# A hybrid decoder layer on eight cores: three first tiles by quarters, the second norm in three places, the last chain by halves

## The chip, the cores and the metric

The kernel runs on the 8 cores of one Trainium2 chip, the same program on each with its own data. The metric is device time of the slowest core in microseconds. Each core has TensorE (PE, matmul), ScalarE (ACT), VectorE (DVE), GpSimd (POOL) and SyncE (SP), which here only issues loads.

## The reference, cut to what matters

One layer of a decoder, depth 1, with a prompt of 512 tokens and 8 sample tokens:

```python
h = rmsnorm(x, norm1)
z = h @ w_in                      # 2048 x 3848, split among three mixers
# A: chunked gMLP, B: sliding-window attention, C: mLSTM
x = x + concat(A, B, C) @ w_out   # 2048 x 2048
z = rmsnorm(x, norm2) @ w_up      # 2048 x 11264
x = x + (silu(conv(z)_gate) * conv(z)_value) @ w_down   # conv: causal, width 3; 5632 x 2048
```

All weights are float32. The conv has three taps and a bias per channel; silu applies to one half of the channels.

## The kernel before

Each core makes 64 of the prompt's tokens and one sample token (NT = 70 columns with what the conv looks back at). The keys, values and gates of mixer C need all tokens before, so the tiles `ck` and `cv` are computed for all 516 columns (x is 16 chunks of 128 rows by 516), split into 318 "early" ones and 198 "side" ones.

**Units.** The weights come as 178 units of 1 MB, each 128 partitions by 2048 floats: 30 units of w_in in the order of `IN_UNITS` (unit 0 ck0, 1 ck1, 2 cv0, 3 bk, 4 and 5 bq, 6 cv1, ..., 17 cv3), 16 of w_out, and 132 of the FFN, in 22 groups of four for w_up and two for w_down. The last ones are w_up of group 21 (units 168 to 171) and w_down of groups 19, 20 and 21 (172 to 177). Each unit is used by halves of 1024 floats. ScalarE rounds a half to fp32r (`hi_half`, L920, one of six places of `w_hi`), VectorE makes the rest of the float, raw minus rounded, in the raw place itself (`lo_half`, L1225), and TensorE multiplies the rounded half with both parts of the tokens and the rest with the upper part (L549 to L559 for tiles, L574 and L578 where tokens are stationary). A done half counts up `half_used`.

**Places and loads.** A raw unit lands in one of 14 places: five of `ring`, one of `ring_x` (free after the gates), four of `ring_e`, which lie on `h_early` (free after unit 17), three of `ring_h` on `h_side`, and one of `ring_o`. A loop (L328) gives each unit the place that is free first, and SyncE (L471) waits in order on `half_used` and issues. `half_no` (L1628) numbers the halves in the order in which TensorE does them.

**The start.** The x of 16 chunks comes in five pieces (2, 2, 4, 4 and 4 chunks). ScalarE and VectorE make its two parts (`h_upper` L939, `h_lower` L1243), and ScalarE squares four chunks at a time (`squares` L933), which VectorE adds up to one row (`sum_squares` L1238, then L1266 and L1272 to L1274, which says `sq_total`). Units 0 and 1 are loaded in three parts (512, 512 and 1024 columns) and done together by quarters of four chunks in `first_tiles` (L507), so that TensorE works while x arrives. Unit 2 is an ordinary tile. Behind its first half TensorE does the step `norm` (L621: the sum over the partitions), behind its second `gates` (L626). ScalarE then takes the root, VectorE the reciprocal (L1373), and only then can a tile be read out of PSUM (`read` L1281), which frees its banks for the next (`TILE_BEFORE`).

**The order of the steps** is written out by hand in three tables (L415 to L436): for each engine, behind which half of which unit which step stands. All engines work in order, so a step that waits holds back the splits behind it. For the FFN the same is done by `after` (L441): work of group g stands n units behind the last w_up unit of that group. `z_out` takes the group out of PSUM, TensorE turns it, `z_in` takes it in, `conv_start` (ScalarE, L1156) and `conv_taps` (VectorE, L1598) do the conv, then `silu` (L1160), `gate_full` (L1604), `gate_upper` (L1164) and `gate_lower` (L1608). For the last group:

```python
        after(ACT_AFTER, n + 3, "conv_start", g)
        after(DVE_AFTER, n + 3, "conv_taps", g)
        after(ACT_AFTER, n + 4 - last, "silu", g)
        after(DVE_AFTER, n + 4 - last, "gate_full", g)
        after(ACT_AFTER, n + 5 - last, "gate_upper", g)
        after(DVE_AFTER, n + 5 - last, "gate_lower", g)
```

so `conv_start` and `silu` both stand behind unit 174 and ahead of 175.

**The second norm** stands behind unit 48 (the third of w_up, U_FFN + 2): VectorE sums four squares to the mean (L1584, L1585), waits for ScalarE's root (`root2` L1170) and takes the reciprocal (L1587). `z_out` of group 0 is the first that needs it.

Of the kernel before, what the change touches and what calls it, by code (L numbers as in the profile page):

```python
# [22 lines left out]
ACT = mybir.ActivationFunctionType  # L23
# [40 lines left out]
TILE_BANK = {("ck", 0): 0, ("ck", 1): 2, ("cv", 0): 4, ("bk", 0): 2, ("cv", 1): 0, ("cv", 2): 4,  # L64
             ("bv", 0): 0, ("cv", 3): 2, ("av", 0): 0, ("av", 1): 2, ("av", 2): 0, ("av", 3): 2}
TILE_BEFORE = {("bk", 0): ("ck", 1), ("cv", 1): ("ck", 0), ("cv", 2): ("cv", 0), ("bv", 0): ("cv", 1),
# [14 lines left out]
SPLITS = 6  # L81
CQ_COLS = 256
UNIT = KC * P
HALF = UNIT // 2
COLS = 512
# [33 lines left out]
def hybrid_layer(nc, io):  # L119
# [201 lines left out]
    EARLY_DONE, SIDE_DONE, GATES_DONE, OWN_DONE = done(IN_UNITS.index(("cv", 3))), half_no(22, 0), half_no(3, 0) + 1, half_no(U_OUT, 0)  # L321
    unit_in = [s(f"unit_in{i}") for i in range(len(raw_places))]
    PARTS = [(0, COLS), (COLS, HALF), (HALF, UNIT)]
    first_in_part = [[s(f"first_part{n}{part}") for part in range(3)] for n in range(2)]
# [3 lines left out]
    for n in range(UNITS):  # L328
        i = min(range(len(raw_places)), key=lambda place: (free_after[place], place))
        place_of.append(i)  # L330
        load_no.append(sum(place == i for place in place_of[2:]))
        load_after.append(free_after[i])
        free_after[i] = half_no(n, 1) + 1
# [11 lines left out]
    def split_no(n, half):  # L345

        return half_no(n, half) + 1 - 4
# [67 lines left out]
    PE_STEPS = {(2, 0): ["norm"], (2, 1): ["gates"], (5, 1): ["rs_turn", "k_norm"], (10, 0): ["rows_out"],  # L415
# [5 lines left out]
    ACT_STEPS = {(5, 0): ["norm"], (5, 1): ["gates"], (6, 1): ["k_square"], (8, 0): ["gates_log", "k_root"], (9, 0): ["gates_exp"],  # L421
# [6 lines left out]
    DVE_STEPS = {(5, 0): ["norm", "read_ck0", "read_ck1", "read_cv0"], (6, 0): ["read_bk0", "gates"], (7, 1): ["rs_tok"],  # L428
# [22 lines left out]
    after(DVE_AFTER, U_FFN + 2, "norm2", 0)  # L451
    after(ACT_AFTER, U_FFN + 2, "root2", 0)
    for g in range(NG):


        n = U_FFN + unit_of("up", g, 3) + (1 if 0 < g < NG - 1 else 0)
        last = 1 if g == NG - 1 else 0
# [47 lines left out]
    @block.tensor  # L505
    def _(pe):
        def first_tiles():  # L507

            for q in range(4):
                half = q // 2  # L510
                for u in range(2):
                    upper, lower = split_at(u, half)
                    part = 2 * min(q, 2) + u + 1
# [76 lines left out]
        def row_unit(u):  # L590

            g, q = row_part(u)
            if q == 0:

                pe.wait_ge(s("tile_read"), (read_no("ck", 1), read_no("cv", 1), read_no("cv", 1), read_no("cv", 3))[g])
# [217 lines left out]
        pe.wait_ge(s("first_in"), 16)  # L813
        for u in range(1, U_OUT):
            if IN_UNITS[u][0] == "cq":
                cq_unit(u)
            elif is_row_group(u):
                row_unit(u)
            elif u > 1:
                tile(u)  # L820
            for name in PE_STEPS.get((u, 1), ()):
                step(name)
# [86 lines left out]
    def _(act):  # L909
# [18 lines left out]
        def hi(n):  # L928

            hi_half(n, 0)  # L930
            hi_half(n, 1)

# [17 lines left out]
        hi_first(1, 0)  # L950
        squares(0)
# [263 lines left out]
    def _(dve):  # L1215
# [11 lines left out]
        def lo(n):  # L1227

            lo_half(n, 0)
            lo_half(n, 1)  # L1230

        def lo_first(u, part):
            a, b = PARTS[part]
            upper = split_at(u, a // HALF)[0][:, a % HALF:a % HALF + b - a]
            dve.wait_ge(s("first_hi"), 2 * part + u + 1)
# [21 lines left out]
        lo_first(1, 0)  # L1257
        h_lower(2)
        lo_first(0, 1)
        lo_first(1, 1)  # L1260
        sum_squares(0)
        h_lower(3)
        lo_first(0, 2)
        lo_first(1, 2)
# [3 lines left out]
        lo_half(2, 0)  # L1268
# [6 lines left out]
        lo_half(2, 1)  # L1275

# [305 lines left out]
        def norm2(_):  # L1582
            dve.wait_ge(s("x_squared"), NC4)
            link(nc.vector.tensor_reduce(out=small[:, 4:5], in_=small[:, 0:4], axis=AX_X, op=ADD))  # L1584
            ts(small[:, 5:6], small[:, 4:5], 1.0 / D, EPS, MULT, ADD).then_inc(s("mean2"), 1)  # L1585
            dve.wait_ge(s("norm2_rooted"), 1)
# [25 lines left out]
        work = {"add_mixed": add_mixed, "h2_full": h2_full, "h2_lower": h2_lower, "norm2": norm2,  # L1612
                "conv_taps": conv_taps, "gate_full": gate_full, "gate_lower": gate_lower}
        for n in range(U_OUT, UNITS + AFTER):
            if U_OUT + 6 <= n < UNITS:
                lo(n)
            for name, g in DVE_AFTER.get(n, ()):
                work[name](g)
# [9 lines left out]
def half_no(n, half):  # L1628

    return n + 2 * half if n < 2 else 2 * n + half  # L1630
# [205 lines left out]
```

## Time and profile before

| | us |
|---|---|
| median of 3 runs | 644.57 (644.14 to 646.26) |
| the profiled run | 645.34 |
| its slowest core's span (core 6) | 643.9 |
| spans of the eight cores | 636.3 to 643.9 |
| PE busy | 613.2 (95%) |
| DVE busy | 561.3 (87%) |
| ACT busy | 485.9 (75%) |
| POOL busy | 23.4 (4%) |
| DMA | 196.15 MB, mean 305 GB/s |

The page's parts are the busy times, the span in 40 slices, the queues, the chain of waits that ended last, the costliest groups of instructions, and the DMA issues. Times in a timeline are from the start of the core's own span. A busy PE is not PE at its peak: matmuls are pipelined, and their durations overlap, so the pace of TensorE is read from the starts.

### The profile page before, as it was taken

The page shows a single profiled execution, that of the slowest core. Times are in us where ns is not written, and L with a number is a line of the kernel's source. Part 1 is how long each engine was busy: PE and PEld are TensorE (multiplying, and loading weights), DVE is VectorE, ACT ScalarE, POOL GpSimd, SP SyncE. Part 2 cuts the span into 40 slices and gives each one's busy share as a digit, 9 for nine tenths or more (in the row PEclk, how much of TensorE's full clock was granted, in tenths as well). Part 3 has the DMA queues.
Part 4 walks back from the last instruction along what each step waited for, and adds up shares of the span by engine and source line. Part 5 has one row for each costly group of instructions (what it writes and reads, how often), then busy time and mean ns, then how long its engine had stood idle before and what let it go on. Part 6 is the DMA issues. An engine that isn't in the chain of part 4 may idle for free.

```text
span 643.9 us, 11033 instructions; the slowest of 8 cores (636.3 to 643.9 us)
## 1 busy us (share of the span) xinstructions
PE 613.2 (95%) x3157; PEld 417.1 (65%) x3157; DVE 561.3 (87%) x820; ACT 485.9 (75%) x697; POOL 23.4 (4%) x52
## 2 busy tenths in 40 slices
PE   2999999999999999889999999999999999999996
PEld 2997989689966666446666666666666666555553
DVE  2888887968898979799999999999999998888896
ACT  4962674647489867798888888888888888777873
POOL 0000000000000000000000000000000000010010
PEclk9999998999999999899999999999999999999998
DMA  8982684739999999999999999999999999999982
GB/s 200 348 288 97 233 262 154 235 135 313 334 344 346 325 340 338 345 364 333 342 346 345 340 330 337 349 345 337 341 333 341 348 340 345 332 345 341 344 296 75
DMA packets 28756, 196.15 MB, mean 305 GB/s; under 512 B 3501, under 2 KB 3765, under 8 KB 5589
## 3 DMA queue, kind: packets, MB, share of 16 engines
q1 hardware_dynamic: 27156, 191.81, 87.5%
q10 hardware_dynamic: 1543, 3.65, 1.8%
q8 instruction: 28, 0.46, 0.3%
q14 instruction: 29, 0.24, 0.2%
HBM read 194.14 MB, written 1.30 MB: 304 GB/s over the span
## 4 chain that ended last, share of the span: by engine, by line
PE 74%; DMA 13%; SPq 4%; DVE 3%; ACT 3%; issue 2%; DVEq 0%; POOL 0%; ACTq 0%; POOLq 0%
PE ps L574 35%; PE ps L578 18%; DMA ring_o<-units 6%; DMA ring_e<-units 5%; PE ps L552 4%; SPq L476 3%; PE ps L549 3%; PE ps L559 2%; PE ps L520 2%; DMA x<-x 2%; PE ps L557 1%; ACT w_hi L920 1%; PE ps L522 1%; PE ps L526 1%; DVE low_ring L1225 1%
## 5 line engine op out<-in xcount | busy, mean ns | idle before, releaser
L1225 DVE TENSOR_TENSOR low_ring<-ring,w_hi 128x1024 fp32r<-128x1024 f32 x148 | 174.5, 1218 | 13.9 <-ACT w_hi L920 13.3
L920 ACT ACTIVATE w_hi<-ring 128x1024 fp32r<-128x1024 f32 x148 | 149.6, 1050 | 37.7 <-PE ps L559 19.3
L574 PE MATMUL ps<-w_hi,h_hi 128*70 128x512 f32 x352 | 139.3, 396 | 2.3 <-ACT w_hi L920 2.3
L574 PE MATMUL ps<-w_hi,h_lo 128*70 128x512 f32 x352 | 138.9, 395 | 0.0
L1225 DVE TENSOR_TENSOR low_ring_e<-ring_e,w_hi 128x1024 fp32r<-128x1024 f32 x90 | 105.8, 1220 | 10.4 <-ACT w_hi L920 10.2
L920 ACT ACTIVATE w_hi<-ring_e 128x1024 fp32r<-128x1024 f32 x90 | 90.6, 1050 | 13.2 <-PE ps L578 5.1
L1225 DVE TENSOR_TENSOR low_ring_h<-ring_h,w_hi 128x1024 fp32r<-128x1024 f32 x66 | 77.6, 1219 | 5.9 <-ACT w_hi L920 5.8
L574 PE MATMUL ps<-w_hi,gate_hi 128*70 128x512 f32 x176 | 70.8, 402 | 4.5 <-DVE gate_lo L1610 2.3
L574 PEld LDWEIGHTS ps<-w_hi,h_hi 128*70 128x70 f32 x352 | 49.3, 140 | 34.7 <-issue 3.3
L574 PEld LDWEIGHTS ps<-w_hi,h_lo 128*70 128x70 f32 x352 | 49.3, 140 | 32.2 <-issue 0.6
L574 PE MATMUL ps<-w_hi,gate_lo 128*70 128x512 f32 x176 | 69.7, 396 | 0.0
L920 ACT ACTIVATE w_hi<-ring_h 128x1024 fp32r<-128x1024 f32 x66 | 65.6, 1047 | 3.9 <-DMA ring_h<-units 3.9
L552 PE MATMUL ps<-h_side,w_hi 128*128 128x396 f32 x160 | 42.5, 350 | 0.0
L1598 DVE SCALAR_TENSOR_TENSOR conv<-zp,param,conv 128x68 f32<-128x68 f32 x176 | 39.0, 283 | 2.3
L578 PE MATMUL ps<-low_ring,h_hi 128*70 128x512 f32 x128 | 40.4, 397 | 0.0
L574 PEld LDWEIGHTS ps<-w_hi,gate_hi 128*70 128x70 f32 x176 | 24.8, 141 | 20.3 <-issue 6.5
L920 ACT ACTIVATE w_hi<-ring_x 128x1024 fp32r<-128x1024 f32 x28 | 28.4, 1050 | 11.2 <-PE ps L559 7.1
L1225 DVE TENSOR_TENSOR low_ring_x<-ring_x,w_hi 128x1024 fp32r<-128x1024 f32 x28 | 33.1, 1218 | 1.8 <-ACT w_hi L920 1.8
L574 PEld LDWEIGHTS ps<-w_hi,gate_lo 128*70 128x70 f32 x176 | 24.9, 142 | 14.3 <-issue 0.6
L1137 ACT ACTIVATE z_tok<-ps,small 70x512 f32<-70x512 f32 x22 | 15.0, 681 | 22.1 <-PE ps L578 22.1
L1156 ACT ACTIVATE conv<-zp,param 128x68 f32<-128x68 f32 x88 | 31.6, 431 | 0.0
L1208 POOL COPY zp<-param 128x8 f32<-128x8 f32 x22 | 14.9, 679 | 455.0 <-ACT zp L1146 455.0
(322 smaller groups left out, 1026.8 us busy)
## 6 DMA issues: line engine op xcount, KB each, us to landing
ring<-units SPq DMA_DIRECT2D x74, 1024.0 KB, 16.9
ring_e<-units SPq DMA_DIRECT2D x45, 1024.0 KB, 18.7
ring_h<-units SPq DMA_DIRECT2D x33, 1024.0 KB, 21.1
ring_x<-units SPq DMA_DIRECT2D x14, 1024.0 KB, 16.6
ring_o<-units SPq DMA_DIRECT2D x10, 1024.0 KB, 22.0
x<-x SPq DMA_DIRECT2D x3, 1032.0 KB, 14.3
param<-param ACTq DMA_DIRECT2D x1, 1187.0 KB, 11.0
x<-x SPq DMA_DIRECT2D x2, 516.0 KB, 8.1
```

The lines of the kernel that those rows point to most:

```text
L476: sp.dma_start(raw(u), io["units"][u]).then_inc(unit_in[place_of[u]], 16)
L520: pe.matmul(ps[:, bank(u), 0:S0], w, h_early[:, k, i, :], start=(k == 0 and i == 0), stop=False, skip_group_check=True)
L549: pe.matmul(ps[:, bank(u), 0:S0], w, h_early[:, k, part, :], start=(k == 0 and part == 0), stop=False, skip_group_check=True)
L552: pe.matmul(side_out(u)[:, 0:2 * NS], w, h_side[:, k, :, :], start=(k == 0), stop=False, skip_group_check=True)
L574: pe.matmul(to, tokens(k, part), upper[:, i * cols:(i + 1) * cols], start=(start and part == 0), stop=False, skip_group_check=True)
L578: mm = pe.matmul(to, tokens(k, 0), lower[:, i * cols:(i + 1) * cols], start=False, stop=stop, skip_group_check=True)
L920: nc.scalar.activation(split_at(n, half)[0], raw(n)[:, half * HALF:(half + 1) * HALF], ACT.Copy).then_inc(s("w_hi"), 1)
L1137: nc.scalar.activation(z_tok[:, g % 2, :], ps[0:NT, g % 2, :], ACT.Copy, scale=small[:, 6:7]).then_inc(s("z_tok"), 1)
L1156: nc.scalar.activation(conv[:, g % 2, i, b, :], zp[:, g % 2, i, b, HALO:NT], ACT.Identity, scale=taps[:, GJ * g + b, i, 2:3], bias=taps[:, ...
L1208: nc.gpsimd.tensor_copy(z[:, :, :, QN:QN + 2], conv_state[:, GJ * g:GJ * g + GJ, :, :].rearrange("p b i w -> p i b w"))\
L1225: tt(lower, raw(n)[:, half * HALF:(half + 1) * HALF], upper.bitcast(F32), SUB).then_inc(s("w_lo"), 1)
L1598: o = stt(out=c, in0=zp[:, g % 2, i, b, w:w + ND], scalar=taps[:, GJ * g + b, i, w:w + 1], in1=c, op0=MULT, op1=ADD)
```

## The change

Four things move.

First, the first three units (`FIRST_UNITS = 3`) are loaded in parts and done together by quarters. ck0 and ck1 swap their banks. The step `norm` goes from behind the first half of unit 2 to ahead of the last quarter of the three tiles, and `first`, which holds its operand, is waited for there. `gates` goes from behind unit 2 to behind unit 3. ScalarE's `norm` goes from (5, 0) to (3, 0), its copy for the gates from (5, 1) to (6, 1); VectorE's `norm` goes from (5, 0) to (3, 0) and the three reads that stood with it to (3, 1) and (4, 1).

Second, the second norm is split: the mean behind unit 48, the root and the reciprocal behind unit 49.

Third, behind the root ScalarE runs a Silu on one column, whose result nothing reads.

Fourth, in the last group `silu` goes behind unit 175, `gate_full` between the two halves of 175, `gate_upper` between the two halves of 176, and `gate_lower` behind 175.

```diff
-TILE_BANK = {("ck", 0): 0, ("ck", 1): 2, ("cv", 0): 4, ("bk", 0): 2, ...
-TILE_BEFORE = {("bk", 0): ("ck", 1), ("cv", 1): ("ck", 0), ...
+TILE_BANK = {("ck", 0): 2, ("ck", 1): 0, ("cv", 0): 4, ("bk", 0): 2, ...
+TILE_BEFORE = {("bk", 0): ("ck", 0), ("cv", 1): ("ck", 1), ...
+FIRST_UNITS = 3
...
-    ..., GATES_DONE, ... = ..., half_no(3, 0) + 1, ...
+    ..., GATES_DONE, ... = ..., half_no(4, 0) + 1, ...
...
-    PE_STEPS = {(2, 0): ["norm"], (2, 1): ["gates"], (5, 1): ["rs_turn", "k_norm"], ...
+    PE_STEPS = {(3, 1): ["gates"], (5, 1): ["rs_turn", "k_norm"], ...
-    ACT_STEPS = {(5, 0): ["norm"], (5, 1): ["gates"], (6, 1): ["k_square"], ...
+    ACT_STEPS = {(3, 0): ["norm"], (6, 1): ["gates", "k_square"], ...
-    DVE_STEPS = {(5, 0): ["norm", "read_ck0", "read_ck1", "read_cv0"], (6, 0): ["read_bk0", "gates"], ...
+    DVE_STEPS = {(3, 0): ["norm"], (3, 1): ["read_ck0", "read_ck1"], (4, 1): ["read_cv0"], (6, 0): ["read_bk0", "gates"], ...
-    after(DVE_AFTER, U_FFN + 2, "norm2", 0)
-    after(ACT_AFTER, U_FFN + 2, "root2", 0)
+    after(DVE_AFTER, U_FFN + 2, "mean2", 0)
+    after(ACT_AFTER, U_FFN + 3, "root2", 0)
+    after(DVE_AFTER, U_FFN + 3, "norm2", 0)
...
-        after(ACT_AFTER, n + 4 - last, "silu", g)
...
+        if g < NG - 1:
+            after(ACT_AFTER, n + 4, "silu", g)
...
+    ACT_MID = {UNITS - 2: "gate_upper"}
+    DVE_MID = {UNITS - 3: "gate_full"}
+    after(ACT_AFTER, UNITS - 3, "silu", NG - 1)
+    after(DVE_AFTER, UNITS - 3, "gate_lower", NG - 1)
...
         load_part(1, 0, COLS)
+        load_part(2, 0, COLS)
         load_x(2)
-        load_part(0, COLS, HALF)
-        load_part(1, COLS, HALF)
+        for u in range(FIRST_UNITS):
+            load_part(u, COLS, HALF)
         load_x(3)
-        load_part(0, HALF, UNIT)
-        load_part(1, HALF, UNIT)
+        for u in range(FIRST_UNITS):
+            load_part(u, HALF, UNIT)
         load_x(4)
         sp.dma_start(first[:], io["first"]).then_inc(s("first_in"), 16)
-        for u in range(2, U_OUT + 8):
+        for u in range(FIRST_UNITS, U_OUT + 8):
             load(u)
...
             for q in range(4):
                 half = q // 2
-                for u in range(2):
+                if q == 3:
+                    pe.wait_ge(s("first_in"), 16)
+                    step("norm")
+                for u in range(FIRST_UNITS):
...
-                pe.wait_ge(s("tile_read"), (read_no("ck", 1), ...
+                pe.wait_ge(s("tile_read"), (read_no("ck", 0), ...
...
         hi_first(1, 0)
+        hi_first(2, 0)
         squares(0)
...
-        hi_first(0, 1)
-        hi_first(1, 1)
+        for u in range(FIRST_UNITS):
+            hi_first(u, 1)
         h_upper(3)
-        hi_first(0, 2)
-        hi_first(1, 2)
+        for u in range(FIRST_UNITS):
+            hi_first(u, 2)
         squares(1)
         h_upper(4)
-        hi_half(2, 0)
         squares(2)
         squares(3)
-        hi_half(2, 1)
...
+            nc.scalar.activation(sq_junk[:, 0:1], small[:, 0:1], ACT.Silu)
...
-                hi(n)
+                hi_half(n, 0)
+                if n in ACT_MID:
+                    work[ACT_MID[n]](NG - 1)
+                hi_half(n, 1)
...
 def half_no(n, half):
 
-    return n + 2 * half if n < 2 else 2 * n + half
+    return n + FIRST_UNITS * half if n < FIRST_UNITS else 2 * n + half
```

VectorE's side (`lo_first`, `lo_half`, `DVE_MID`) is changed in the same way as ScalarE's.

## Rows read from the trace of the kernel before

**Rows 1.** the page's slices, each digit a fortieth of core 6's span

```profile
DMA  8982684739999999999999999999999999999982
```

**Rows 2.** the cores: span, granted TensorE clock

```profile
core 6: 643.9 us, clock 0.992
core 7: 638.5 us, clock 0.994
```

**Rows 3.** windows of core 6: busy (count) by engine, PEclk, DMA share, GB/s

```profile
20.00:30.00 10.00, 10.00 (x71) 10.00 (x70) 9.25 (x16) 8.43 (x15) 0.00 (x0) 1.00 1.03 381
98.00:100.00 2.00, 2.00 (x9) 2.00 (x8) 2.00 (x5) 0.00 (x0) 0.00 (x0) 0.50 0.00 0
140.00:150.00 10.00, 10.00 (x76) 9.33 (x75) 6.43 (x11) 2.56 (x3) 2.06 (x1) 1.00 0.44 145
```

**Rows 4.** timeline of SyncE, 30 to 150 us: start, us, what

```profile
143.64 3.35 SPq L476 DMA_DIRECT2D ring_e<-units  x4
```

**Rows 5.** waits of ScalarE, 560 to 644 us: total, times, longest

```profile
ACT w_hi L920 <- DMA ring<-units: 4.2, 5, 1.1
```

**Rows 6.** timeline of TensorE, first tiles, norm and gates, core 6

```profile
21.46 0.47 PE L520 MATMUL ps<-h_early,w_hi 128*128 128x318 f32 x2
...
24.38 0.48 PE L520 MATMUL ps<-h_early,w_hi 128*128 128x318 f32 x2
...
45.57 1.05 PE L624 MATMUL ps<-sq,first 128*128 128x258 f32 x4
46.27 0.65 PE L549 MATMUL ps<-h_early,w_hi 128*128 128x318 f32 x2
...
52.39 3.69 PE L633 MATMUL ps<-x,w_gate 128*32 128x258 f32 x64
```

**Rows 7.** timelines of ScalarE and VectorE, 20 to 45 us, core 6

```profile
22.18 0.56 ACT L943 ACTIVATE h_early<-x,scale 128x318 fp32r<-128x318 f32 x1 [1.55 <-DMA x<-x]
...
23.19 0.55 DVE L1248 SCALAR_TENSOR_TENSOR h_early<-x,scale,h_early 128x318 fp32r<-128x318 f32 x1 [0.27 <-ACT h_side L944]
...
26.55 2.36 DVE L1236 TENSOR_TENSOR low_ring<-ring,w_hi 128x1024 fp32r<-128x1024 f32 x2
...
38.82 1.24 DVE L1241 TENSOR_TENSOR sq<-sq 128x1032 f32<-128x1032 f32 x1 [0.61 <-ACT sq L937]
...
42.90 0.69 DVE L1274 TENSOR_TENSOR sq<-sq 128x516 f32<-128x516 f32 x1
```

**Rows 8.** timeline of TensorE at the second norm, core 6, then core 5

```profile
261.29 0.58 PE L574 MATMUL ps<-w_hi,h_hi 128*70 128x512 f32 x1 [2.27 <-ACT w_hi L920]
...
260.97 0.42 PE L574 MATMUL ps<-w_hi,h_hi 128*70 128x512 f32 x1 [2.30 <-ACT w_hi L920]
```

**Rows 9.** windows of core 6, then core 5, 262 to 264 us

```profile
262.00:264.00 2.00, 2.00 (x6) 1.09 (x5) 2.00 (x3) 1.99 (x3) 0.00 (x0) 0.50 0.99 348
...
262.00:264.00 2.00, 1.78 (x9) 1.08 (x9) 2.00 (x3) 1.68 (x2) 0.00 (x0) 1.00 0.99 340
```

**Rows 10.** waits of TensorE on core 7, 0 to 60 us

```profile
PE ps L520 <- DVE h_side L1249: 2.0, 1, 2.0
```

**Rows 11.** timelines of ScalarE, VectorE and TensorE, last chain, core 6

```profile
622.91 2.01 ACT L920 ACTIVATE w_hi<-ring_h 128x1024 fp32r<-128x1024 f32 x2 [0.26 <-DMA ring_h<-units]
624.82 1.44 ACT L1156 ACTIVATE conv<-zp,param 128x68 f32<-128x68 f32 x4
...
628.55 1.99 ACT L920 ACTIVATE w_hi<-ring 128x1024 fp32r<-128x1024 f32 x2
...
626.35 1.88 DVE L1598 SCALAR_TENSOR_TENSOR conv<-zp,param,conv 128x68 f32<-128x68 f32 x8
...
629.73 0.42 PE L574 MATMUL ps<-w_hi,gate_hi 128*70 128x512 f32 x1 [2.17 <-ACT w_hi L920]
...
639.19 0.62 PE L578 MATMUL ps<-low_ring_e,gate_hi 128*70 128x512 f32 x2
```

**Rows 12.** window of core 6, 629 to 630 us

```profile
629.00:630.00 1.00, 0.27 (x2) 0.20 (x3) 0.35 (x2) 1.00 (x2) 0.00 (x0) 1.00 0.10 41
```

More of the change, by code:

```diff
@@ L319, in hybrid_layer @@
     hi_places = [w_hi[:, i, :] for i in range(SPLITS)]
-    EARLY_DONE, SIDE_DONE, GATES_DONE, OWN_DONE = done(IN_UNITS.index(("cv", 3))), half_no(22, 0), half_no(3, 0) + 1, half_no(U_OUT, 0)
+    EARLY_DONE, SIDE_DONE, GATES_DONE, OWN_DONE = done(IN_UNITS.index(("cv", 3))), half_no(22, 0), half_no(4, 0) + 1, half_no(U_OUT, 0)
     unit_in = [s(f"unit_in{i}") for i in range(len(raw_places))]
     PARTS = [(0, COLS), (COLS, HALF), (HALF, UNIT)]
-    first_in_part = [[s(f"first_part{n}{part}") for part in range(3)] for n in range(2)]
+    first_in_part = [[s(f"first_part{n}{part}") for part in range(3)] for n in range(FIRST_UNITS)]
     free_after = [0] * RAW + [EARLY_DONE] * RAW_E + [SIDE_DONE] * RAW_H + [GATES_DONE, OWN_DONE]
@@ L330, in hybrid_layer @@
         place_of.append(i)
-        load_no.append(sum(place == i for place in place_of[2:]))
+        load_no.append(sum(place == i for place in place_of[FIRST_UNITS:]))
         load_after.append(free_after[i])
@@ L345, in split_no @@
     def split_no(n, half):
-        return half_no(n, half) + 1 - 4
+        return half_no(n, half) + 1 - 2 * FIRST_UNITS
     def is_row_group(u):
@@ L409, in store @@
         eng.dma_start(dst, src).then_inc(s("stored"), 16)
-    PE_STEPS = {(2, 0): ["norm"], (2, 1): ["gates"], (5, 1): ["rs_turn", "k_norm"], (10, 0): ["rows_out"],
+    PE_STEPS = {(3, 1): ["gates"], (5, 1): ["rs_turn", "k_norm"], (10, 0): ["rows_out"],
                 (10, 1): ["keys", "group0"], (12, 1): ["cq_turn", "scores0"], (13, 1): ["c_scores"], (15, 1): ["v_own"],
@@ L420, in hybrid_layer @@
                 (31, 1): ["v_mix"]}
-    ACT_STEPS = {(5, 0): ["norm"], (5, 1): ["gates"], (6, 1): ["k_square"], (8, 0): ["gates_log", "k_root"], (9, 0): ["gates_exp"],
+    ACT_STEPS = {(3, 0): ["norm"], (6, 1): ["gates", "k_square"], (8, 0): ["gates_log", "k_root"], (9, 0): ["gates_exp"],
                  (11, 0): ["group0"], (12, 1): ["q_root0"], (13, 0): ["decays", "bias"], (14, 0): ["cq_tok"], (16, 1): ["scores0"],
@@ L427, in hybrid_layer @@
                  (35, 0): ["mix_a"]}
-    DVE_STEPS = {(5, 0): ["norm", "read_ck0", "read_ck1", "read_cv0"], (6, 0): ["read_bk0", "gates"], (7, 1): ["rs_tok"],
+    DVE_STEPS = {(3, 0): ["norm"], (3, 1): ["read_ck0", "read_ck1"], (4, 1): ["read_cv0"], (6, 0): ["read_bk0", "gates"], (7, 1): ["rs_tok"],
                  (8, 0): ["gate_rows", "k_norm"], (11, 0): ["read_cv1", "g_scale", "q_sum0"], (12, 0): ["q_scale0", "rows_out"],
@@ L461, in hybrid_layer @@
         after(DVE_AFTER, n + 3, "conv_taps", g)
-        after(ACT_AFTER, n + 4 - last, "silu", g)
-        after(DVE_AFTER, n + 4 - last, "gate_full", g)
-        after(ACT_AFTER, n + 5 - last, "gate_upper", g)
-        after(DVE_AFTER, n + 5 - last, "gate_lower", g)
+        if g < NG - 1:
+            after(ACT_AFTER, n + 4, "silu", g)
+            after(DVE_AFTER, n + 4, "gate_full", g)
+            after(ACT_AFTER, n + 5, "gate_upper", g)
+            after(DVE_AFTER, n + 5, "gate_lower", g)
+    ACT_MID = {UNITS - 2: "gate_upper"}
+    DVE_MID = {UNITS - 3: "gate_full"}
+    after(ACT_AFTER, UNITS - 3, "silu", NG - 1)
+    after(DVE_AFTER, UNITS - 3, "gate_lower", NG - 1)
     block = ctx.enter_context(nc.Block())
@@ L812, in _ @@
         first_tiles()
-        pe.wait_ge(s("first_in"), 16)
-        for u in range(1, U_OUT):
+        for u in range(FIRST_UNITS, U_OUT):
             if IN_UNITS[u][0] == "cq":
@@ L818, in _ @@
                 row_unit(u)
-            elif u > 1:
+            else:
                 tile(u)
@@ L1234, in lo_first @@
             upper = split_at(u, a // HALF)[0][:, a % HALF:a % HALF + b - a]
-            dve.wait_ge(s("first_hi"), 2 * part + u + 1)
+            dve.wait_ge(s("first_hi"), FIRST_UNITS * part + u + 1)
             tt(raw_places[place_of[u]][1][:, a:b], raw(u)[:, a:b], upper.bitcast(F32), SUB).then_inc(s("first_lo"), 1)
@@ L1257, in _ @@
         lo_first(1, 0)
+        lo_first(2, 0)
         h_lower(2)
-        lo_first(0, 1)
-        lo_first(1, 1)
+        for u in range(FIRST_UNITS):
+            lo_first(u, 1)
         sum_squares(0)
         h_lower(3)
-        lo_first(0, 2)
-        lo_first(1, 2)
+        for u in range(FIRST_UNITS):
+            lo_first(u, 2)
         sum_squares(1)
@@ L1267, in _ @@
         h_lower(4)
-        lo_half(2, 0)
         sum_squares(2)
@@ L1610, in gate_lower @@
             tt(gate_lo[:, g % 2, :, :], gate[:, g % 2, :, :], gate_hi[:, g % 2, :, :].bitcast(F32), SUB).then_inc(s("gate_lo"), 1)
-        work = {"add_mixed": add_mixed, "h2_full": h2_full, "h2_lower": h2_lower, "norm2": norm2,
+        work = {"add_mixed": add_mixed, "h2_full": h2_full, "h2_lower": h2_lower, "mean2": mean2, "norm2": norm2,
                 "conv_taps": conv_taps, "gate_full": gate_full, "gate_lower": gate_lower}
@@ L1615, in _ @@
             if U_OUT + 6 <= n < UNITS:
-                lo(n)
+                lo_half(n, 0)
+                if n in DVE_MID:
+                    work[DVE_MID[n]](NG - 1)
+                lo_half(n, 1)
             for name, g in DVE_AFTER.get(n, ()):
```

19 lines of the change are left out of this document (6 added, 13 removed).

## The prediction

> **What bounds the kernel now.** I read the page's slices first. The DMA digits stand at 9 from the tenth slice (145 us) to the last but two [rows 1], while the digits before them run from 2 to 9. So the span has two parts. The per-core view [rows 2] gives the core that matters: 6 is the last, at 643.9 us, and core 7 ends 5.4 us earlier. The windows of core 6 [rows 3] show the end of the first part: a DMA share of 0.44 from 140 to 150 us, though the engines can do 1.03, as from 20 to 30 us. What happens at that border stands in SyncE's timeline [rows 4]: at 143.64 us the four places of ring_e are handed out, because unit 17, the last wide tile, is done with h_early. From there to the last load the 16 DMA engines are full. And late in the kernel ScalarE waits for transfers: the first of five such rows shows 4.2 us for ring alone between 560 and 644 us [rows 5].
>
> So: before 143.6 us TensorE sets the pace (its unit 17 releases the stream), then about 155 units stream at whatever the DMA engines give, and behind the last landings lies a tail that TensorE, ScalarE and VectorE set. The time moves by (a) the shift of unit 17, (b) the shift of the tail, and not by what TensorE gains in the middle.
>
> **The change, part by part** (on core 6; sums are against its span of 643.9 us).
>
> *First three tiles.* One tile-quarter costs TensorE 24.38 - 21.46 = 2.92 us [rows 6]. The third tile's first quarter starts where the second tile's next quarter started, at 24.38 - 2.92 = 21.46, and six more quarters follow, so TensorE is at the last quarter at 21.46 + 7 x 2.92 = 41.9 us. There it now waits for the norm's sum. When is that ready? SyncE issues two 256 KB pieces more ahead of the fourth x piece, which ScalarE took up at 22.18 [rows 7]. At 381 GB/s [rows 3] they put it at about 23.6. The fifth x piece has 1 MB more ahead of it (2.8 us); ScalarE is done with the fourth's work, h_upper 3.2, three splits 2.9 and a square 1.8, at 31.5, by when it should be there. VectorE started h_lower 1.0 us behind the x piece (23.19 [rows 7]): now 24.6. Then come its four pairs, 3.2 us by the start of the splits behind them at 26.55, three splits of 1.18 (2.36 for two [rows 7]; 3.5), to 31.3; the second sum of squares, which waits for ScalarE's square at 31.5, and its pair to 34.2; h_lower 3.2 to 37.4; one sum 1.2 to 38.6; then the stretch from the last sum's start to the end of L1274, in this trace 43.59 - 38.82 = 4.8 [rows 7]: 43.5 us, where it stood before. What the third tile's loads cost this chain is paid back by the two halves of unit 2 that leave it.
>
> So TensorE, which came to the norm at 45.57 us with the sum waiting for it, now comes 1.6 us before it. Norm 0.7 (46.27 - 45.57 [rows 6]) and three quarters 8.8: the three tiles and the norm are done at 43.6 + 0.7 + 8.8 = 53.1 us. Before, the same work ended at 52.39, when the gates began [rows 6]. **The start loses 0.7 us.** Bounds: if the sum came at 41.9, it would gain 0.9; if x landed 2 us later than I have it, it would lose 2.7.
>
> *What moves with it.* `first` must be there at 41.9, not 45.6: it landed 19.9 us behind its issue, and with 1 MB more ahead this is about 33 us, no wait. The loads of units 5, 6 and 8 are released at done halves 4, 5 and 8 and not 3, 4 and 7; the first of them goes out at about 47. TensorE needs unit 5 only behind the gates at 66, so 0. Unit 3 needs bank 2 read: behind the sum stand on VectorE two splits, the reciprocal and read_ck0, some 8.2 us, so 51.7, and TensorE is there at 53.1. The gates behind unit 3 keep their work and their wait for ScalarE's copy, so they move but cost the same. POOL waits on the norm only for two memsets; ScalarE's three DMAs of w_gate and rows move by 0.6 us. All 0.
>
> *Second norm.* Split in three, with the Silu table loaded early, it removes up to 2.27 us of TensorE's wait at 261 us and the half clock behind it [rows 8, 9]. Cover: the stream, which is full there. TensorE comes to its next wait for a landing earlier and waits longer: 0. If that cover were gone it would be worth 2.3 us plus 1.7 us of half clock.
>
> *Last chain.* The last four units now. ScalarE makes the last conv_start at 624.82, VectorE the taps 626.35 to 628.2, and silu stands in front of unit 175's split, so it starts only at 628.55 and TensorE sits idle 2.17 us [rows 11]. Then its clock drops and unit 175 takes 4.4 instead of 2.8 us. Now silu is behind the splits: ScalarE splits 175 from 626.25 to 628.2; TensorE starts at 627.45, waits for VectorE's lower half (taps to 628.2, 1.2 for the half) until 629.4, so 1.1 us; gate_full is in between; second half 630.9, unit 175 ends 631.3. gate_upper comes at 629.8, gate_lower at 631.1; unit 176 starts at 631.3, waits 0.1 and ends 634.2, unit 177 at 637.0. Before, the last matmul ended at 639.8 [rows 11]. **The tail gains 2.7 us.** This asks for landings: the loads end at 630 us (0.10 of the engines are busy in the microsecond before [rows 12]), and unit 174 was waited for until 622.9 [rows 11]; three more units at even steps give about 625.3, 627.6 and 630.0, and the splits would need them at 626.3, 628.6 and 631.1. So no new wait, with 1 us to spare. Low end: if they bind, the tail gains what the half clock alone cost, 4.4 - 2.8 = 1.6. High end: if VectorE's half came in time, all of it, 2.2 + 1.6 = 3.8. I take 2.7, since both engines' order there is in the tables.
>
> **Sum:** +0.7 - 2.7 = **-2.0 us** on core 6: 641.9. The profiled run reads 645.34 around that span; the median of the three runs is 644.57, and I take the shift from there: **642.6 us**.
>
> **The clock.** It is the term that I can't place. On core 6 a pause of 2.27 us was followed by a granted clock of 0.50; on core 5 one of 2.30 us at the same instruction by 1.00 [rows 8, 9]. So equal pauses cost 0 or about 1.7 us, and core 6 also loses it at 98 us, behind the short matmuls of rows_out (0.50 [rows 3]), which may come out either way again. The new wait of 1.6 us is shorter than either pause. The Trainium skill (TensorE: Matmul & The Clock Gate, What's actually happening) says that the chip looks at activity on a schedule of its own that doesn't start with the kernel; by that rule the new wait is a draw on every core, and the trace's two like pauses with unlike ends agree with it.
>
> **Rivals.**
> - *The new wait takes the clock.* The new 1.6 us pause drops the clock on one of the last cores, or on an early one. Core 7 had 2.0 us of waiting for x among the first tiles [rows 10] and would now wait nearer 3 us for the same sum, so it can lose 2 us and the clock, and come level with core 6. +1.6: 644.2. For: the pauses above. Against: they were longer. 0.22.
> - *The last landings bind, or the start loses 2 us:* the tail gives 1.6 only (643.7), or VectorE's chain ends 2 us late without costing the clock (644.6). For: 1 us to spare at the landings. Against: no landing is waited for there now. 0.11.
> - *The clock is kept behind rows_out on the last cores:* -1.6 more, 641.0. For: it hangs on nothing that the kernel sets. Against: every last core must be lucky. 0.12.
> - *The middle counts.* TensorE, not the stream, sets the end, and the second norm's 4.0 us arrive: 638.6. Against: the DMA digits and ScalarE's waits [rows 1, 5]. 0.05. The Trainium skill (Perfetto Trace Analysis, Optimizing DMA Performance, Optimization Strategies) says to free the matmul engine wherever it idles for other engines; by that rule this part pays. The full DMA slices in the middle say that it doesn't.
> - *Slower than before: the sum of squares is late.* The fifth x piece lands behind all three tiles' second pieces. If it comes at 35 rather than 31 us, h_lower starts at 36, the sum is ready at 47, TensorE waits 5 us and the clock is gone: the start loses 4.2 + 1.6 = 5.8, less 2.7: 647.7. It decides from a loss of 2.7 us on, that is a sum ready at 45.5. For: one microsecond of x counts in full. Against: 381 GB/s in this stretch. 0.06.
> - My forecast, 642.6 with a range of its own of 641.8 to 643.4: 0.44.
>
> **The numbers.** A measurement can tell about 0.3%, 1.9 us, from no change; the bound is at 642.65, so my forecast lies on it. Faster by over 0.3%: half of the forecast (0.22) and the two cases below it (0.17): 0.39. Slower: the last rival and the edge of the first: 0.07. Within: the rest, 0.54. The range leaves out the middle's case and the upper part of the slow one: 640.8 to 645.2.
>
> **What would show it.** Right: TensorE idle once between 41 and 44 us, released by VectorE's last sum, gates at about 58 us; ring_e issued at about 144.3; DMA digits as before; TensorE without its two pauses at 261 and 280 and yet in waits for landings from 500 us on; at the end one pause of about 1 us, released by VectorE's split, and no half clock. Wrong: no wait at the norm; the first ring_e issue more than 1 us off; a tail, from the last conv_start to the last matmul, above 13 us (15.0 before, 12.2 forecast); or an end that moves by more than the sum of the start's and the tail's shifts, which would say that the middle counts.

## The result and the profile after

The changed kernel takes **647.9 us** (median of 5 runs) against 645.2 us for the kernel before (5 runs, 644.1 to 646.3): ratio 1.0042, 95% interval 1.0025 to 1.0058. One of its five runs took 662.9 us, with two cores at a granted clock of 0.948, and is left out of the ratio. The change is slower by 2.7 us where 2.0 us less was forecast, and 2.7 us above the upper end of the range. In its profiled run (648.76 us) core 4 ends last; [rows 2] has the same view of before.

The cores of the changed kernel:

```profile
core 0: 645.8 us, clock 0.989
core 1: 636.9 us, clock 0.997
...
core 4: 647.2 us, clock 0.989
```

The DMA slices of its page, against [rows 1]:

```profile
DMA  8956664757999999999999999999999999999992
```

They are full from the eleventh slice on, where before it was from the tenth; what differs lies ahead of that. SyncE's timeline on core 4 answers to [rows 4]: the first loads into ring_e go out 3.5 us later than on core 6 of before (the view ends inside the group, so it counts three of the four).

```profile
147.14 2.78 SPq L483 DMA_DIRECT2D ring_e<-units  x3
```

On the mean of the eight cores this issue moved from 141.8 to 146.1 us, +4.3. From there to the last conv_start the mean went from 479.6 to 480.2 us, +0.6, and from the last conv_start to the start of the last matmul from 14.1 to 11.8 us, -2.3. Together that is +2.6; the mean span moved by +2.7. So **the loss is made in the first 147 us, and the tail's gain arrives.**

TensorE's timeline shows where; first core 4, then core 1, at the norm and the gates (in brackets: idle time before, and who ended it), against [rows 6]. The row at 62.41 is cut by the end of its view, so of the gates' matmuls it counts 12:

```profile
46.13 2.06 PE L635 MATMUL ps<-sq,first 128*128 128x258 f32 x4 [8.93 <-DVE sq L1278]
62.41 0.86 PE L644 MATMUL ps<-x,w_gate 128*32 128x258 f32 x12
...
42.25 1.11 PE L635 MATMUL ps<-sq,first 128*128 128x258 f32 x4 [0.43 <-DVE sq L1278]
56.81 3.70 PE L644 MATMUL ps<-x,w_gate 128*32 128x258 f32 x64
```

Core 4 stands at the norm for 8.93 us, cores 0, 3 and 7 for 7.2 to 8.8, cores 2, 5 and 6 for 2.2 to 3.1, core 1 for 0.43. From the norm to the gates core 1 takes 14.56 us and core 4 16.28. The windows of core 4 say why (us, busy and count of PE, PEld, DVE, ACT, POOL, granted clock, DMA share, GB/s):

```profile
44.00:48.00 4.00, 1.87 (x5) 1.52 (x6) 3.62 (x4) 0.00 (x0) 0.00 (x0) 0.50 0.00 0
48.00:52.00 4.00, 4.00 (x23) 3.99 (x22) 2.92 (x1) 2.59 (x4) 0.16 (x2) 0.77 0.02 4
```

The clock comes back from 0.50 (1.2 GHz) only behind 48 us. All seven cores that waited 2.2 us or more take 16.1 to 16.8 us for that stretch, 1.5 to 2.2 more than core 1.

Why is the sum late? ScalarE on core 4, against [rows 7]:

```profile
26.83 1.06 ACT L936 ACTIVATE w_hi<-ring 128x1024 fp32r<-128x1024 f32 x1 [0.66 <-DMA ring<-units]
29.92 1.06 ACT L936 ACTIVATE w_hi<-ring 128x1024 fp32r<-128x1024 f32 x1 [2.03 <-DMA ring<-units]
31.16 1.06 ACT L936 ACTIVATE w_hi<-ring 128x1024 fp32r<-128x1024 f32 x1 [0.19 <-DMA ring<-units]
32.13 1.91 ACT L942 ACTIVATE sq<-x 128x2064 f32<-128x2064 f32 x1
```

It waits for the three third parts in turn, and behind them stand the second square, the work on the fifth x piece and two more squares. The pieces come slowly here. Windows from 0 to 28 us: cores 4 and 5 of the kernel before,

```profile
0.00:28.00 28.00, 18.80 (x110) 18.67 (x111) 16.71 (x32) 19.90 (x36) 0.21 (x4) 1.00 0.89 266
...
0.00:28.00 28.00, 15.78 (x88) 15.34 (x89) 15.24 (x31) 18.09 (x33) 0.21 (x4) 1.00 0.89 265
```

cores 4 and 5 of the changed one,

```profile
0.00:28.00 28.00, 19.21 (x120) 19.05 (x120) 14.81 (x32) 17.50 (x33) 0.21 (x4) 1.00 0.90 232
...
0.00:28.00 28.00, 15.35 (x87) 14.91 (x88) 14.84 (x32) 18.44 (x35) 0.21 (x4) 1.00 0.91 272
```

and the part from 12 to 28 us of the changed one:

```profile
12.00:28.00 16.00, 16.00 (x111) 15.96 (x109) 10.33 (x22) 11.29 (x22) 0.00 (x0) 1.00 0.97 261
...
12.00:28.00 16.00, 15.35 (x87) 14.91 (x88) 13.28 (x29) 14.82 (x29) 0.00 (x0) 1.00 1.03 355
```

From 12 to 28 us the 16 DMA engines are busy on both cores, but core 4 gets 261 GB/s and core 5 355. It is so in every pair (0 and 1, 2 and 3, 4 and 5, 6 and 7): one core gets 261 to 292, the other 340 to 355. Before, it was 277 to 281 and 332 to 343, with the same four, 0, 3, 4 and 7, at the lower rate. By itself that window misleads, because these four had got more ahead of it: from 4 to 8 us of the changed kernel they have 243 to 263 GB/s and the others 83 to 117. What counts is the sum. From 0 to 28 us all eight cores had 262 to 271 GB/s before, so none had fallen behind; now cores 0, 3, 4 and 7 have 231 to 245 and the others 270 to 276. **The shortfall came with the new order of the loads.**

These four are the cores that now wait over 7 us, and for two reasons. Their sum is late, and their first pieces come early, so TensorE is ahead: on these four it is at the last quarter at 37.2 to 39.6 us, on the others at 40.9 to 41.8. The sum that the prediction followed, core 6's, came at 44.6 us, only 1.1 late.

The tail, against [rows 11]: ScalarE, then TensorE on core 4.

```profile
630.73 1.43 ACT L1160 ACTIVATE conv<-zp,param 128x68 f32<-128x68 f32 x4
...
635.41 0.64 PE L589 MATMUL ps<-low_ring,gate_hi 128*70 128x512 f32 x2 [0.64 <-DVE low_ring L1234]
...
642.40 0.62 PE L589 MATMUL ps<-low_ring_e,gate_hi 128*70 128x512 f32 x2
```

One pause of 0.64 us, ended by VectorE's split, and 12.3 us from the last conv_start to the end of the last matmul, where it was 15.0.

### The profile page after: what moved, and what is told of

Read it like the earlier page. It is cut to its first block, busy times and chain, and to the rows that moved or that the text cites. A ratio compares the mean times of both kernels' runs of the same rounds, so it can differ in the third digit from the quotient of the medians.

```text
span 647.2 us, 11044 instructions; the slowest of 8 cores (636.9 to 647.2 us)
## 1 busy us (share of the span) xinstructions
PE 611.4 (94%) x3157; PEld 414.7 (64%) x3157; DVE 561.2 (87%) x821; ACT 486.7 (75%) x699; POOL 23.8 (4%) x52
## 4 chain that ended last, share of the span: by engine, by line
PE 70%; DMA 14%; DVE 5%; ACT 4%; issue 3%; SPq 3%; DVEq 0%; ACTq 0%
PE ps L585 35%; PE ps L589 18%; DMA ring_h<-units 5%; DMA ring_o<-units 5%; PE ps L563 4%; DMA ring<-units 3%; PE ps L570 2%; SPq L483 2%; PE ps L560 2%; ACT w_hi L930 1%; DVE low_ring L1234 1%; PE ps L568 1%; SPq L490 1%; PE ps L893 1%; DVE conv L1602 1%
## 5 line engine op out<-in xcount | busy, mean ns | idle before, releaser
L1234 DVE TENSOR_TENSOR low_ring<-ring,w_hi 128x1024 fp32r<-128x1024 f32 x146 | 172.2, 1217 | 9.9 <-ACT w_hi L930 9.0
L930 ACT ACTIVATE w_hi<-ring 128x1024 fp32r<-128x1024 f32 x146 | 147.8, 1050 | 38.1 <-DMA ring<-units 13.8
L563 PE MATMUL ps<-h_side,w_hi 128*128 128x396 f32 x144 | 36.2, 346 | 0.0
L531 PE MATMUL ps<-h_early,w_hi 128*128 128x318 f32 x96 | 24.4, 339 | 8.8 <-ACT w_hi L936 8.8
## 6 DMA issues: line engine op xcount, KB each, us to landing
ring<-units SPq DMA_DIRECT2D x73, 1024.0 KB, 16.1
```

The source lines that it names most:

```text
L531: pe.matmul(ps[:, bank(u), 0:S0], w, h_early[:, k, i, :], start=(k == 0 and i == 0), stop=False, skip_group_check=True)
L563: pe.matmul(side_out(u)[:, 0:2 * NS], w, h_side[:, k, :, :], start=(k == 0), stop=False, skip_group_check=True)
L930: nc.scalar.activation(split_at(n, half)[0], raw(n)[:, half * HALF:(half + 1) * HALF], ACT.Copy).then_inc(s("w_hi"), 1)
L1234: tt(lower, raw(n)[:, half * HALF:(half + 1) * HALF], upper.bitcast(F32), SUB).then_inc(s("w_lo"), 1)
```

## The experiments

They ran on three other chips. The kernel before takes 664.5 us on the first, where six of the eight cores have a mean granted clock of 0.93 to 0.94 and only cores 0 and 1 have 0.99, and 652.3 and 652.0 us on the other two (0.99 on all). Each ratio is to the kernel before on the same chip, with its 95% interval. Where a mean over cores is given, it is over all timed runs but one of 712.7 us of the kernel before.

**First chip: which part costs what.** `start_only` has `FIRST_UNITS = 3` with its steps and banks, and of the rest nothing:

```diff
+    after(DVE_AFTER, U_FFN + 2, "norm2", 0)
+    after(ACT_AFTER, U_FFN + 2, "root2", 0)
...
+        last = 1 if g == NG - 1 else 0
+        after(ACT_AFTER, n + 4 - last, "silu", g)
```

> Only the first part of the change: three first tiles by quarters, the norm ahead of their last quarter, the gates behind unit 3; the second norm and the last chain as before. Theory (the sum of squares is late and TensorE waits at the norm on most cores): the changed kernel lost 2.7 us although its last chain is some 2.7 us shorter, so this part alone should lose about 5.4 us, 650.6 us, ratio 1.008. TensorE waits for the sum 3 to 9 us on the cores that end last and shows half clock behind it. Rival (the loss comes from the last chain or the second norm, the start costs only the 0.7 us of the prediction): within 1 us of the kernel before, 646. Rival (the stream takes up what the start loses, as it took up pauses of the middle): 645 to 647 with long waits at the norm all the same.

Measured: 669.3 us, ratio **1.0083 (1.0040 to 1.0127)**, 4.8 us between the medians; on cores 0 and 1 +3.4 us. Seven cores wait 2.5 to 7.8 us for the sum, core 6 2.3, and ring_e goes out at 142.9 to 150.3 us. Core 7, its last:

```profile
46.70 2.06 PE L629 MATMUL ps<-sq,first 128*128 128x258 f32 x4 [7.81 <-DVE sq L1268]
```

The loss sits in the start, as expected, a little less than worked out.

`tail_only` is the kernel before with the last chain's four places alone (`silu` and `gate_lo` behind unit 175, `gate_full` and `gate_upper` by halves).

> Only the last chain by halves; everything else as before. Theory: the tail from the last conv_start to the last matmul falls from 15.0 to 12.2 us, the time by 2 to 2.7 us, ratio 0.996 to 0.997. Rival (the last landings bind, or the tail was paid for by the start): less than 1 us, ratio 0.999 to 1.000.

Measured: 662.2 us, ratio 0.9975 (0.9912 to 1.0039). The interval takes in no change; the mean over all cores fell by 1.8 us (654.7 to 652.8, each within 0.2), on cores 0 and 1 by 2.4. The gain is there, at the lower end of what was expected.

`tail_norm2` adds the second norm:

```diff
-    after(DVE_AFTER, U_FFN + 2, "norm2", 0)
-    after(ACT_AFTER, U_FFN + 2, "root2", 0)
+    after(DVE_AFTER, U_FFN + 2, "mean2", 0)
+    after(ACT_AFTER, U_FFN + 3, "root2", 0)
+    after(DVE_AFTER, U_FFN + 3, "norm2", 0)
...
+            nc.scalar.activation(sq_junk[:, 0:1], small[:, 0:1], ACT.Silu)
```

> The last chain by halves and the second norm in three places, with the start as before. Theory (the second norm's pause is hidden by the full stream): same as the last chain alone within 0.5 us, ratio 0.996 to 0.997, and no pauses at 261 and 280 us. Rival (the middle counts): 2 to 4 us less than the last chain alone, ratio 0.990 to 0.993.

Measured: 659.3 us, ratio **0.9931 (0.9902 to 0.9960)**. Both theories are right, each on its cores. Against tail_only the mean of cores 0 and 1 moves by +0.3 us (638.4 and 638.7, each within 0.4), that of the six others by **-2.5** (657.6 and 655.2, within 0.3). How much of the 2.5 is the pause and how much the half clock behind it, these runs don't separate: the mean granted clock of the six is also higher by up to 0.003. Windows of tail_only on core 0, then on core 3, show the difference:

```profile
400.00:500.00 100.00, 100.00 (x452) 60.92 (x451) 94.69 (x132) 85.53 (x119) 3.72 (x10) 1.00 1.00 340
...
400.00:500.00 100.00, 100.00 (x421) 60.96 (x420) 89.72 (x124) 80.42 (x110) 2.65 (x10) 0.90 1.00 340
```

At a granted clock of 0.90 ScalarE on core 3 waits for no landing at all between 290 and 600 us; what it waits for longest is TensorE. Its waits for TensorE are the longest on core 0 too, but there it also waits for landings, the longest of these groups being

```profile
ACT w_hi L925 <- DMA ring<-units: 3.7, 5, 1.0
```

So where the clock is whole the stream hides the second norm's pause, and where it is at 0.90 TensorE sets the pace of the middle and the pause counts.

`norm_third_gates` is the changed kernel with the norm ahead of the last quarter of the third tile alone, and the gates behind the three tiles:

```diff
-                if q == 3:
-                    pe.wait_ge(s("first_in"), 16)
-                    step("norm")
                 for u in range(FIRST_UNITS):
+                    if q == 3 and u == FIRST_UNITS - 1:
+                        pe.wait_ge(s("first_in"), 16)
+                        step("norm")
...
         first_tiles()
+        step("gates")
```

> The changed kernel with the norm one place later, ahead of the last quarter of the third tile only (5.8 us later in TensorE's order), and the gates right behind the three tiles, as they stood before. Loads, splits and squares are as in the changed kernel. Theory (the wait for the sum is the loss): TensorE comes to the norm at about 43 to 47.5 us instead of 37 to 42, so the wait falls by 5.8 us, to at most 3 us on the cores that had 9 and to nothing on the others; the gates start at 50 to 53 us, the first ring_e load goes out at 140 to 144 us, and with the shorter tail the time is 641.5 to 643 us, ratio 0.995 to 0.997. Rival (the later landings of x and units slow the start in themselves, whatever the norm waits for): no better than 647, ring_e at 146 to 148.

Measured: 661.0 us, ratio 0.9956 (0.9930 to 0.9983). The norm is waited for on four cores, 1.4 to 1.7 us, the gates start at 49.9 to 51.7 us, ring_e goes out at 141.5 to 145.2 us. If parts add up, the changed kernel would take 664.5 + 4.8 - 5.2 = 664.1 us here, so moving the wait 5.8 us down TensorE's order, and the gates ahead of unit 3 with it, gives back about 3 of the 4.8 us. It stays 1.7 us above tail_norm2: three tiles by quarters bring nothing even so. A new wait takes 1.3 us of it, TensorE's waits on core 7:

```profile
PE ps L635 <- DVE sq L1279: 1.4, 1, 1.4
PE ps L669 <- DVE gates L1385: 1.3, 1, 1.3
```

**Second chip: why the sum is late.** `order_only` is start_only with another order on ScalarE, and VectorE's to match:

```diff
         h_upper(3)
-        for u in range(FIRST_UNITS):
-            hi_first(u, 2)
         squares(1)
+        hi_first(0, 2)
+        hi_first(1, 2)
         h_upper(4)
         squares(2)
         squares(3)
+        hi_first(2, 2)
```

> The start of the change alone (as start_only), loads as there, but on ScalarE and VectorE the second square and its sums stand ahead of the splits of the third parts, and the third tile's last split behind the fourth square. Theory A (the sum is late because ScalarE waits in its order for weight pieces ahead of the square and of the fifth x piece): the last sum of squares starts 2 to 3 us earlier on the cores that had it at 45 to 46.5 us, no core later than 44; TensorE's wait at the norm falls from 3 to 8 us to 1 to 5; the time is 2 us below start_only's 5 us loss, ratio to before about 1.004. Theory B (the x piece itself lands too late): the last sum stays at 43 to 46.5, ratio about 1.008.

Measured: 657.3 us, ratio 1.0076 (1.0049 to 1.0103). Theory A falls: the last sum starts at 45.1 to 49.5 us, later than in start_only, which ran on the first chip (42.8 to 46.4). On core 1 ScalarE now waits for the fifth x piece itself:

```profile
36.30 0.56 ACT L942 ACTIVATE h_early<-x,scale 128x318 fp32r<-128x318 f32 x1 [3.65 <-DMA x<-x]
```

The wait at the norm is nearly gone (at most 1.9 us), but on that core TensorE waits 6.1 us for a split of a third part instead. Whatever ScalarE takes first, the other is late.

`x_ahead_start` is order_only with one load more moved:

```diff
         load_part(1, HALF, UNIT)
         load_x(4)
+        load_part(2, HALF, UNIT)
```

> As order_only, and the fifth x piece is loaded ahead of the third tile's last 512 KB. Theory A: another 1 us at most, since that is what 512 KB takes of the DMA engines; ratio about 1.003. Theory B: this one moves the last sum to 41 to 43 us, as before the change, and ratio 1.003 to 1.004, where order_only alone stays at 1.008. In both, TensorE still waits 1 to 4 us on cores where it is at the last quarter at 37 to 39 us.

Measured: 656.3 us, ratio 1.0053 (1.0032 to 1.0073). The last sum splits in two: 42.0 to 43.5 us on cores 1, 2, 4 and 6, 46.7 to 47.3 on the other of each pair. The first four are where Theory B has them; on the late ones the wait has moved to the third parts (6.4 us on core 7), and the two cores that end last, 0 and 7, are among them. So B holds on half of the cores only. (The expectation's 1 us for 512 KB is too low: at 340 GB/s it is 1.5.)

`loads3` takes the kernel before and loads unit 2 in three parts at the places of the change:

```diff
         load_part(1, 0, COLS)
+        sp.dma_start(raw(2)[:, 0:COLS], ...)
...
         load_part(1, COLS, HALF)
+        sp.dma_start(raw(2)[:, COLS:HALF], ...)
...
         load_part(1, HALF, UNIT)
+        sp.dma_start(raw(2)[:, HALF:UNIT], ...)
         load_x(4)
```

> The kernel before with one thing of the change: unit 2 is loaded in three parts at the places in the queue that the change gives it (256 KB ahead of the third x piece, 256 KB ahead of the fourth, 512 KB ahead of the fifth). Two instructions of SyncE more, the engines' order as before. Theory B (landings): the last sum starts 2 to 4 us later than before's 40.5 to 42.9 us, at 43 to 46, and TensorE, which comes to the norm at 42.7 to 45.6, waits 1 to 2 us there; ratio 1.001 to 1.004. Theory A (order of the engines): the last sum moves by 1 to 2 us, at most to 44.5, no wait at the norm, ratio 0.999 to 1.001.

Measured: 656.4 us, ratio **1.0061 (1.0042 to 1.0080)**: the order of the loads alone costs 4 us, more than either theory had. From 0 to 28 us cores 0, 2, 4 and 7 have 212 to 227 GB/s here and the others 264 to 270, as in the changed kernel. The last sum starts at 44.3 to 44.9 us on cores 1, 3, 5 and 6 and at 46.5 to 47.9 on 0, 2, 4 and 7, again one of each pair. But TensorE doesn't wait at the norm; on core 4 it waited before, for a third part (3.3 us) and for x (1.6), and comes to the norm at 51.8 us.

```profile
30.46 0.54 PE L523 MATMUL ps<-h_early,w_hi 128*128 128x318 f32 x2 [3.32 <-ACT w_hi L929]
38.19 0.53 PE L523 MATMUL ps<-h_early,w_hi 128*128 128x318 f32 x2 [1.64 <-DVE h_side L1253]
51.83 1.05 PE L627 MATMUL ps<-sq,first 128*128 128x258 f32 x4
```

`tail_norm2_b` is tail_norm2 again.

> The last chain by halves and the second norm in three places, the start as before, once more. Theory (both hidden or not as the clock has it): on cores at a granted clock of 0.99 it is 2 to 2.7 us below the kernel before, all of it from the last chain, ratio 0.996; if the chip gives its cores 0.93 again, TensorE and not the stream sets the middle, and the second norm's 1.8 us come on top, ratio 0.993. Rival: no more than the last chain's 2 us in either case.

Measured: 650.2 us, ratio **0.9969 (0.9950 to 0.9988)**, as worked out for whole clocks.

**Third chip: the wait by itself, and two attempts at a better start.** `late_sum` has the loads and the order of before, and VectorE busy with nothing ahead of the last sums:

```diff
         sum_squares(3)
+        for _ in range(4):
+            link(tt(sq_2[:, 2:4, :], sq_2[:, 2:4, :], sq_2[:, 2:4, :], ADD))
```

> The kernel before with nothing of the change, but VectorE makes four additions of 1.2 us (1.4 with the gap between linked ones) on a buffer that nothing reads, right ahead of the last sums of the squares. The loads are as before. The sum is ready 5.6 us later, at 47 to 49 us, and TensorE, which comes to the norm at 42.7 to 45.6 us, waits some 3 to 4 us there. Theory (a wait for the sum ahead of unit 18's loads counts in full, with the half clock behind it): 3.3 to 5.5 us slower, ratio 1.005 to 1.0085, ring_e issued 3 to 6 us later. Rival (the stream behind takes it up): under 1 us, ratio below 1.0015.

Measured: 657.3 us, ratio **1.0075 (1.0047 to 1.0103)**, 4.9 us by the ratio. TensorE waits 2.4 to 4.7 us, and ring_e goes out at 146.3 to 149.6 us. Core 0, the norm and the gates:

```profile
51.07 2.06 PE L624 MATMUL ps<-sq,first 128*128 128x258 f32 x4 [4.22 <-DVE sq L1276]
60.10 3.26 PE L633 MATMUL ps<-x,w_gate 128*32 128x258 f32 x56
```

That is 9.0 us between them, where before had 6.8 [rows 6]. TensorE waits for nothing in between, and its granted clock is 0.50 from 50 to 54 us, so these 2.2 us are the half clock's. A wait at this place counts in full and more. The loads stand as before, and from 0 to 28 us the eight cores have 255 to 262 GB/s: no core falls behind.

`three_rs` is norm_third_gates with

```diff
-    PE_STEPS = {(5, 1): ["rs_turn", "k_norm"], ...
+    PE_STEPS = {(6, 1): ["rs_turn", "k_norm"], ...
```

> As norm_third_gates (three tiles by quarters, norm ahead of the third tile's last quarter, gates right behind, last chain and second norm as changed), and the turn of the norm's root with the key norm's sums stands behind unit 6, not unit 5, which takes away the 1.3 us for which TensorE waited there. Theory: ring_e goes out at 140.5 to 144 us, as with the start of before; the time is that of tail_norm2 within 1 us. Rival (three tiles by quarters still pay once nothing waits): 1 to 2 us below tail_norm2.

Measured: 658.7 us, ratio 1.0101 (1.0078 to 1.0124). A miss: VectorE stands 7.3 us at rs_tok, which waits for that turn, and TensorE waits for VectorE's splits behind it (TensorE's waits, core 1):

```profile
PE ps L589 <- DVE low_ring_x L1235: 7.3, 1, 7.3
```

It took a wait of 1.3 us away and put one of 7.3 in its place.

`three_rs_x` adds to it the order and the load of x_ahead_start.

> As three_rs, with the fifth x piece loaded ahead of the third tile's last 512 KB and the second square ahead of the third parts' splits. Theory (the landings of x and of the third parts on the later core of a pair hold TensorE up, not the norm alone): the norm is never waited for, but the third parts are split 2 us later, so the last cores gain nothing: within 1 us of three_rs. Rival (landings of x alone counted): 1 to 2 us below three_rs.

Measured: 663.1 us, ratio 1.0171 (1.0148 to 1.0195). It has the same 7.3 us. The norm is nowhere waited for, and on four cores, one of each pair, TensorE comes to it at 53.1 to 54.0 us, held by the third parts; on the others at 46.6 to 47.8. Not within 1 us of three_rs, but 4.4 above.

`tail_norm2_c` is tail_norm2 once more.

> The last chain by halves and the second norm in three places, the start as before: the measure for the two kernels above on the same chip. Ratio 0.993 to 0.997, by the granted clock that the chip gives.

Measured: 651.0 us, ratio 0.9975 (0.9952 to 0.9998). On all three chips this version is below the kernel before, and on the first below every kernel with the new start. It is the one to keep.

## Why the prediction was wrong

**The failed step is the landing of the pieces in the first term** ("At 381 GB/s they put it at about 23.6", "by when it should be there"), together with TensorE's arrival at 41.9 us: both were read off core 6 and taken for all. On core 6 they nearly held: the fourth x piece was taken up at 22.3 us (forecast 23.6), the fifth at 32.6 (31.5), TensorE reached the last quarter at 44.63 - 3.12 = 41.5 (41.9), the sum came at 44.6 (43.5). On core 4 the sum came at 46.1, 2.6 us late, and TensorE was there at 46.13 - 8.93 = 37.2, 4.7 us early: 1.6 + 2.6 + 4.7 = 8.9 us of wait. There the third parts of the units held ScalarE up before x could: it waited 2.9 us for them (on core 6 0.57 us) and took up the fifth x piece at 33.95 us without a wait. In order_only, where ScalarE came to that piece sooner, the piece was late too.

The rate of the kernel before was no warning, since up to 28 us its eight cores had received the same within 3%; it was the rate of another order of loads. What that trace did show is that the cores differ. TensorE came to the norm at 43.3 us on core 4, 2.3 us ahead of core 6, and ScalarE of core 4 already waited 2.04 us for a third part. That core had time to spare (its sum was done at about 41.2 us). The new barrier took the lead away and made it the last: its first ring_e loads went out at 147.1 us instead of 139.7.

The forecast for core 6 itself, 641.9 us, met 641.5, but not by its own steps: ring_e moved by 1.85 us there and not by 0.7, and from there to the last conv_start the core took 1.8 us less than before. The tail then gave its 2.7.

- *Start, +0.7:* measured +4.8 us on the first chip, and +4.3 at ring_e in the two first profiles. Both halves of the cause were run alone: the loads' order (1.0061) and a late sum with the loads as before (1.0075). They are two prices of one shortage, not a sum: in order_only and x_ahead_start the wait only changed its place. That loads3 and late_sum show the two halves of this very loss is argued from their sizes; no run has the change's order of the engines with even shares.
- *The clock:* I took the new wait for a draw, and it is one. In the changed kernel's profile the clock fell on all seven cores that waited 2.2 us or more, 1.5 to 2.2 us each, and core 1 with 0.43 us kept it. But in start_only cores 4 and 6 waited 2.54 and 2.26 us and kept 1.00, and in order_only core 6 fell to 0.50 after 1.93 us. The Trainium skill (TensorE: Matmul & The Clock Gate, What's actually happening) calls the throttled state the default that activity releases; core 4's windows agree with it: 0.95 from 36 to 40 us, 0.50 from 40 to 48, while TensorE stood and just after, and 1.00 from 52.
- *Tail, -2.7:* right on the path (12.3 us against 12.2 forecast; no half clock), with the pause 0.64 us instead of 1.1. In the time it is worth 1.8 to 2.4 on the means over cores.
- *Second norm, 0:* right at whole clock (+0.3, within the error). But only the pause at 261 us shrank, to 0.80 us; that at 280 is still 1.89. And the cover is the clock's: on the cores with about 0.93 on the mean it was worth 2.5 us, where I had named 2.3 and 1.7 for the half clock if the cover is gone.
- *Which rival came:* the slower one with 0.06, "the sum of squares is late", whose price of 647.7 us met 647.9. That the sum is late and the clock goes with it is right. The rest met by luck: on core 4 the third parts held ScalarE up and not x, the wait was 7 to 9 us and not 5, and the core that ended last had been 4.9 us ahead of core 6, from which the price was worked out. Its chance was set by one microsecond of slack on core 6, and so was far too small.
- *The last core:* [rows 2] shows cores 6 and 7. Core 1 ended at 643.7 us, only 0.2 before core 6, so a gain had to reach both.
- *Rows_out's clock:* half clock there on one core (5) in the changed kernel's profile, on four (1, 2, 5 and 6) in that of before; it is no part of the loss and hides a little of it.

What stays open is why the new order of loads leaves one core of each pair behind, and which one it will be. It was 0, 3, 4 and 7 in the first two profiles, 0, 2, 4 and 7 in loads3. No run here sets it.

## What to carry to other kernels

Before a wait for data goes ahead of work that doesn't need it, work out both of its ends on every core: when the data are there, and when the engine is. A core that had a lead becomes the last behind a new barrier. The rate at which pieces land under one order of loads needn't hold for another: the new order alone, tried first on the kernel before, would have shown 4 of the 4.8 us. Reordering the engines behind late loads only moved the wait. Gains at the end of the chain (the tail here) and gains in the middle are different goods: the second count only where TensorE, not the stream, sets the pace, and that can change with the clock that a chip grants.

## What the runs showed of the hardware

- Whether the two cores of a pair get equal shares in the first microseconds went with the order of the loads. From 0 to 28 us all eight cores had 262 to 271 GB/s before and 255 to 262 in late_sum, which has the same order. With the new order one of each pair had 231 to 245 and the other 270 to 276; with the new order and nothing else (loads3) 212 to 227 and 264 to 270. From 12 to 28 us the DMA engines of both cores of a pair were busy (0.97 and 1.03 on cores 4 and 5) at 261 and 355 GB/s. The Trainium skill (HBM Reference, Specifications) says that the two cores of a domain share its bandwidth and that each gets about 358 GB/s when both stream. One of each pair came near that from 12 to 28 us; the other stayed 18 to 27% below it.
- A pause of 1.9 to 2.5 us of TensorE was followed by half clock on some cores (after 1.93 us in order_only, 2.21 in the changed kernel) and by full clock on others (after 2.26 and 2.54 us in start_only).
- One chip gave 0.93 to 0.94 of the clock to six cores for whole runs and 0.99 to two, and there the kernel took 664.5 us instead of 645 to 652. Parts of a change were worth other amounts on it.
